# An 18th weight slot in two pieces, and slots given out in order of release, in a hybrid encoder layer

## Chip, cores and metric

One Trainium2 chip (trn2), 8 cores. All cores run the same program, each on 64 of the 512 tokens, and exchange nothing. The time is device microseconds of the slowest core.

## What is computed

One encoder layer on x (1, 512, 2048) in float32: a combined input projection, a gated convolution group (31 taps) beside a dilated-attention group of 8 heads, an output projection, and a feed-forward part of width 5632 with a 3-tap convolution.

```python
h = rmsnorm(x, norm1_g)
u = h @ w_in                                            # 2048 x 5120
a_out = conformer_conv_group(u[..., :2 * CONV_CH], ...)  # GLU, 31 taps, layernorm, swish
b_out = dilated_attention_group(u[..., 2 * CONV_CH:], ...)
x = x + concatenate([a_out, b_out]) @ w_out             # 2048 x 2048
h2 = rmsnorm(x, norm2_g)
u = depthwise_conv_seq(h2 @ w_up, ffn_dw_w, ffn_dw_b)   # 2048 x 11264
x = x + (silu(u[..., :FFN_DIM]) * u[..., FFN_DIM:]) @ w_down   # 5632 x 2048
```

## The kernel before

Every core reads all four weight matrices from HBM once, in float32. They are cut into 188 **chunks** of 512 x 512 numbers, 1 MiB each, stored as 128 rows of 8 KB, one row a partition. `chunk_plan` fixes the order in which all engines work through them: chunks 0 to 39 are the input projection, 40 to 55 the output projection (`C_OUT` = 40), 56 to 187 the feed-forward part (`C_FFN` = 56), where "up" chunks and "down" chunks alternate and the last twelve are all "down". A chunk is two **units** (halves of 128 x 1024 numbers).

Each unit passes three engines in the plan's order. ScalarE copies it, rounded, into `w_high` (`split_high`, line 527 is the helper that all its operations go through); VectorE writes the rest into `w_low` (`split_low`, line 820); TensorE multiplies, three products for each pair of tiles in the projections (lines 1127 to 1129), two in "down" (line 1371). `w_high` and `w_low` have room for 5 units. When VectorE has split the second unit of a chunk, the memory of that chunk is free again.

The memory for a raw chunk is a **slot** (8 KB a partition, `w_raw0`, `w_raw1`, ...). There are 17. The input projection uses slots 0 to 3 in turn. The other 13 lie over tensors that die on the way: slots 4 to 9 over the split tokens, 10 to 12 over the keys (`S_KEY_ROWS`, `S_KEY_HIGH`, `S_KEY_LOW`), 13 over the convolution's input, 14 and 15 over the values, 16 (`S_MIX`) over the input of the output projection. `slot_plan` gives each chunk its slot: from chunk 40 on by `SLOT_ORDER` (16 entries), from chunk 56 on by `LATER_ORDER` (17 entries) over and over.

SyncE (SP) issues all transfers, in order, from one queue. `fetch(c)` waits until the slot is free: for a slot that held a chunk before, until VectorE has split that chunk's second unit (semaphore `w_low_ready`); for one over a dead tensor, on that tensor's last reader (`unit_done`, `k_turned`, `score_made`, ...). Then it issues one DMA of 1 MiB (line 492); the last two chunks but one and the last go in two and three parts. After chunk 56 (`RESIDUAL_AFTER`) SP waits for `probs_turned` of all 8 heads and issues the load of the residual rows (line 513), and only then looks at chunk 57. A wait on SP holds up all that stands behind it.

Of the kernel before, what the change touches and what calls it, by code (L numbers as in the profile page):

```python
# [22 lines left out]
ACT = mybir.ActivationFunctionType  # L23
# [145 lines left out]
SLOTS = S_MIX + 1  # L169
SLOT_ORDER = [0, 1, 2, 4, 5, S_V_HIGH, S_V_LOW, S_CONV, 3, S_KEY_ROWS, 6, 7, 8, 9, S_KEY_HIGH, S_KEY_LOW]  # L170

LATER_ORDER = SLOT_ORDER + [S_MIX]
RESIDUAL_AFTER = C_OUT + len(SLOT_ORDER)

# [17 lines left out]
def hybrid_encoder_layer(nc, x_t, x_rows, w_in, w_out, w_up, w_down, params, consts, out):  # L192
    plan, slots = chunk_plan(), slot_plan()
    with ExitStack() as ctx:
# [11 lines left out]
        par, o = place("channel_params", [P, P_ALL], F32, 0)  # L206
        con, o = place("constants", [P, K_ALL], F32, o)
# [19 lines left out]
        raw_slots = {}  # L227
# [58 lines left out]
        up_mid, e = place("up_middle_tap", [P, 2, KC * ROWS], F32, e)  # L286
        square_out, e = place("square_out", [P, NCOL], F32, e)
# [22 lines left out]
        hid_third, _ = place("hidden_parts_third", [P, KC, 2 * ROWS], F32R, o)  # L310
        assert last <= o

# [12 lines left out]
        def raw(c):  # L325
            return raw_slots[slots[c][0]]

# [65 lines left out]
        def arrivals(c):  # L393
            return 16 * slots[c][1]
# [53 lines left out]
        def _(sp):  # L448
            def fetch(c):
# [3 lines left out]
                if before is not None:  # L453

                    sp.wait_ge(w_low_ready, splits_for(2 * before + 1))
                elif S_TOKENS <= slot < S_TOKENS + TOKEN_SLOTS:

                    sp.wait_ge(unit_done, 2 * (C_OUT - DT // KC + (slot - S_TOKENS) // 2 + 1))
                elif slot == S_KEY_ROWS:

                    sp.wait_ge(k_turned, HEADS)
                elif slot == S_CONV:

                    sp.wait_ge(conv_low_ready, 2)
                elif slot in (S_V_HIGH, S_V_LOW):

                    sp.wait_ge(pv_done, 1)
                elif slot in (S_KEY_HIGH, S_KEY_LOW):

                    sp.wait_ge(score_made, HEADS)  # L470
                elif slot == S_MIX:

                    sp.wait_ge(unit_done, 2 * C_FFN)
# [12 lines left out]
                elif c == CHUNKS - 1:  # L486

                    for arrived, at in ((last_in, slice(0, HALF)), (late_in, slice(HALF, HALF + NCOL)),
                                        (w_arrived[slot], slice(HALF + NCOL, 2 * HALF))):
                        sp.dma_start(raw(c)[:, at], w[kg, n][:, at]).then_inc(arrived, 16)  # L490
                else:
# [31 lines left out]
        def _(act):  # L523
# [5 lines left out]
            def split_high(u):  # L529
# [15 lines left out]
                activate(w_high[:, u % SPLITS, :], raw(c)[:, HALF * half:HALF * (half + 1)], ACT.Copy  # L545
# [254 lines left out]
        def _(dve):  # L800
# [13 lines left out]
            def split_low(u):  # L814
# [5 lines left out]
                v.tensor_tensor(w_low[:, u % SPLITS, :], raw(u // 2)[:, HALF * half:HALF * (half + 1)],  # L820
# [627 lines left out]
```

## Time and profile before

| | |
|---|---|
| median of 3 runs | 708.63 us |
| profiled execution | 707.1 us |
| its span (slowest core, core 4) | 705.3 us |
| spans of the 8 cores | 697.8 to 705.3 us |
| TensorE busy | 673.3 us (95%) |
| VectorE busy | 586.1 us (83%) |
| ScalarE busy | 554.2 us (79%) |
| moved by DMA | 203.91 MB, mean 289 GB/s |

A span runs from the first to the last instruction of a core; the profiled execution's own time is 1.8 us above its span. A busy TensorE says little here: the matmuls are pipelined and their ends are modelled, so a matmul that waits in the pipeline counts as busy. How the transfers fill the span has to be read by stretches.

### The profile page before, as it was taken

The numbers are of one execution on the slowest core, as the hardware profiler recorded it, in microseconds if no ns is written. First come the engines' busy times: TensorE is split into PE (matmuls) and PEld (weight loads), VectorE is DVE, ScalarE is ACT, GpSimd is POOL, SyncE is SP. The second block draws the span as 40 slices with busy tenths as digits, with TensorE's granted clock in tenths as the row PEclk, the third lists the DMA queues.
The fourth block names the chain that finished last, engine by engine and source line by source line (L and its number), as shares of the span: only waits on it lengthen the run. The fifth ranks groups of instructions, "written<-read, shape, count | busy, mean of one in ns | idle before, by whom it ended". The sixth has DMA issues, their size and how long they took to land.

```text
span 705.3 us, 8475 instructions; the slowest of 8 cores (697.8 to 705.3 us)
## 1 busy us (share of the span) xinstructions
PE 673.3 (95%) x3010; PEld 453.4 (64%) x3010; DVE 586.1 (83%) x848; ACT 554.2 (79%) x878; POOL 0.2 (0%) x4
## 2 busy tenths in 40 slices
PE   9999999999999999999989999999999889889886
PEld 5877777777778887655656666666665445445543
DVE  4578789898977645789989999999998888888985
ACT  4665968888767645679989999999997878788883
POOL 0000000000000000000000000000000000000000
PEclk9999999999999999999999999999999999999999
DMA  8996765755643899999999999999999999999992
GB/s 217 335 324 227 239 203 179 225 193 184 226 133 119 307 291 301 322 343 331 342 348 341 325 344 344 343 335 330 346 336 348 339 335 336 347 339 333 344 331 77
DMA packets 29815, 203.91 MB, mean 289 GB/s; under 512 B 3467, under 2 KB 3467, under 8 KB 6155
## 3 DMA queue, kind: packets, MB, share of 16 engines
q1 hardware_dynamic: 29773, 203.37, 86.3%
q8 instruction: 24, 0.39, 0.2%
q14 instruction: 18, 0.15, 0.1%
HBM read 202.83 MB, written 0.52 MB: 288 GB/s over the span
## 4 chain that ended last, share of the span: by engine, by line
PE 42%; DMA 29%; DVE 17%; ACT 8%; issue 3%; SPq 1%; ACTq 0%; DVEq 0%
DMA w_raw<-w_up_dram 19%; DVE w_low L820 14%; PE acc L1127 8%; PE acc L1129 8%; PE acc L1128 8%; DMA w_raw<-w_in_dram 5%; DMA w_raw<-w_down_dram 5%; ACT w_high L527 5%; PE side L1127 4%; PE side L1128 4%; PE side L1129 4%; PE acc L1371 2%; ACT up_conv L527 1%; DVE up_conv L966 1%; ACT up_middle_tap L527 1%
## 5 line engine op out<-in xcount | busy, mean ns | idle before, releaser
L820 DVE TENSOR_TENSOR w_low<-w_raw,w_high 128x1024 fp32r<-128x1024 f32 x373 | 439.1, 1220 | 85.3 <-ACT w_high L527 83.2
L527 ACT ACTIVATE w_high<-w_raw 128x1024 fp32r<-128x1024 f32 (+1 forms) x377 | 383.0, 1055 | 86.9 <-PE acc L1129 32.1
L1127 PE MATMUL side<-w_high,h_high 128*66 128x512 f32 (+1 forms) x448 | 179.0, 400 | 10.6 <-DVE w_low L820 10.3
L1128 PE MATMUL side<-w_low,h_high 128*66 128x512 f32 (+1 forms) x448 | 176.6, 394 | 0.0
L1129 PE MATMUL side<-w_high,h_low 128*66 128x512 f32 (+1 forms) x448 | 176.2, 393 | 0.0
L1127 PEld LDWEIGHTS side<-w_high,h_high 128*66 128x66 f32 (+1 forms) x448 | 62.9, 140 | 60.9 <-DVE w_low L820 25.8
L1127 PE MATMUL acc<-w_high,h_high 128*128 128x512 f32 x240 | 94.4, 393 | 0.1
L1129 PE MATMUL acc<-w_high,h_low 128*128 128x512 f32 x240 | 93.6, 390 | 0.0
L1128 PE MATMUL acc<-w_low,h_high 128*128 128x512 f32 x240 | 93.5, 390 | 0.0
L1129 PEld LDWEIGHTS side<-w_high,h_low 128*66 128x66 f32 (+1 forms) x448 | 62.9, 140 | 41.0 <-issue 0.4
L1128 PEld LDWEIGHTS side<-w_low,h_high 128*66 128x66 f32 (+1 forms) x448 | 63.0, 141 | 35.6 <-issue 0.4
L1371 PE MATMUL acc<-w_high,hidden_parts 128*128 128x512 f32 x126 | 52.8, 419 | 8.9 <-DVE w_low L820 8.9
L1127 PEld LDWEIGHTS acc<-w_high,h_high 128*128 128x128 f32 x240 | 45.1, 188 | 10.3 <-DVE w_low L820 0.6
L1129 PEld LDWEIGHTS acc<-w_high,h_low 128*128 128x128 f32 x240 | 45.0, 188 | 9.5
L1128 PEld LDWEIGHTS acc<-w_low,h_high 128*128 128x128 f32 x240 | 45.1, 188 | 9.2
L1371 PE MATMUL acc<-w_low,hidden_parts 128*128 128x512 f32 x126 | 49.9, 396 | 0.0
L527 ACT ACTIVATE tap_products<-glu_t,channel_params 128x66 f32<-128x66 f32 x120 | 31.3, 339 | 11.0 <-DVE tap_product_sum L898 9.3
L1371 PEld LDWEIGHTS acc<-w_high,hidden_parts 128*128 128x128 f32 x126 | 23.7, 188 | 24.1 <-DVE w_low L820 17.5
L527 ACT ACTIVATE up_conv<-turn,channel_params 128x64 f32<-128x64 f32 x88 | 35.5, 403 | 0.0
L527 ACT ACTIVATE up_middle_tap<-turn,channel_params 128x64 f32<-128x64 f32 x88 | 28.0, 318 | 0.0
L1371 PEld LDWEIGHTS acc<-w_low,hidden_parts 128*128 128x128 f32 x126 | 23.8, 189 | 4.4 <-issue 0.2
L885 DVE SCALAR_TENSOR_TENSOR conv<-glu_t,channel_params,conv 128x66 f32<-128x66 f32 x120 | 26.2, 279 | 0.0
(157 smaller groups left out, 567.4 us busy)
## 6 DMA issues: line engine op xcount, KB each, us to landing
w_raw<-w_up_dram SPq DMA_DIRECT2D x88, 1024.0 KB, 29.8
w_raw<-w_down_dram SPq DMA_DIRECT2D x42, 1024.0 KB, 32.4
w_raw<-w_in_dram SPq DMA_DIRECT2D x38, 1024.0 KB, 6.6
w_raw<-w_out_dram SPq DMA_DIRECT2D x16, 1024.0 KB, 8.9
x_first<-x_t_dram SPq DMA_DIRECT2D x4, 512.0 KB, 9.8
w_raw<-w_in_dram SPq DMA_DIRECT2D x4, 512.0 KB, 11.2
x_raw<-x_t_dram SPq DMA_DIRECT2D x4, 512.0 KB, 23.5
w_raw<-w_down_dram SPq DMA_DIRECT2D x3, 512.0 KB, 31.8
```

What stands on the lines that cost most here:

```text
L527: return nc.scalar.activation(*args, **kwargs)
L820: v.tensor_tensor(w_low[:, u % SPLITS, :], raw(u // 2)[:, HALF * half:HALF * (half + 1)], w_high[:, u % SPLITS, :].bitcast(F32), ALU.subtr ...
L885: ins = v.scalar_tensor_tensor(out=y, in0=src, scalar=w, in1=y, op0=ALU.mult, op1=ALU.add)
L966: v.scalar_tensor_tensor(out=y, in0=turn[:, part, QROWS * t + 2:QROWS * t + 2 + ROWS], scalar=param(P_FW + 3 * f + 2), in1=y, op0=ALU.mult ...
L1127: mm(bank, high(j), wh, start=first and j == 0, stop=False)
L1128: mm(bank, high(j), wl, start=False, stop=False)
L1129: done = mm(bank, low(j), wh, start=False, stop=last and j == KC // 2 - 1)
L1371: done = mm(acc[:, n, :], hid[i % 3][:, half + j, :], w[:, u % SPLITS, NCOL * j:NCOL * (j + 1)], start=i == 0 and half + j == 0 and w is w ...
```

## The change

- `SLOTS` becomes 18. The new slot, `S_PIECES` (number 17), is in two pieces of 4 KB a partition: one over the table of distances and log counts in the constants, the other behind the first 8 KB of `residual_rows`, over the end of `q_high` and so on to `probs`. A chunk in it is fetched with two DMAs of 512 KiB, and both add to one semaphore, so `arrivals` counts 32 for it. Its first use waits for `probs_turned` of all 8 heads. `split_high` and `split_low` take their half from the piece (`raw_half`).
- `hidden_parts_third`, which lay where the second piece needs room, moves behind `up_middle_tap`.
- The orders change: `SLOT_ORDER` has 18 entries, with slots 0 and 1 in it twice, and `LATER_ORDER` has 18. `RESIDUAL_AFTER` stays chunk 56.

```diff
--- before.py
+++ after.py
@@ -166,11 +166,13 @@
 S_TOKENS = BASE_SLOTS
 S_KEY_ROWS, S_KEY_HIGH, S_KEY_LOW, S_CONV, S_V_HIGH, S_V_LOW, S_MIX = range(
     S_TOKENS + TOKEN_SLOTS, S_TOKENS + TOKEN_SLOTS + 7)
-SLOTS = S_MIX + 1
-SLOT_ORDER = [0, 1, 2, 4, 5, S_V_HIGH, S_V_LOW, S_CONV, 3, S_KEY_ROWS, 6, 7, 8, 9, S_KEY_HIGH, S_KEY_LOW]
-
-LATER_ORDER = SLOT_ORDER + [S_MIX]
-RESIDUAL_AFTER = C_OUT + len(SLOT_ORDER)
+S_PIECES = S_MIX + 1
+SLOTS = S_PIECES + 1
+SLOT_ORDER = [0, 1, 2, 4, 5, S_V_HIGH, S_V_LOW, S_CONV, S_KEY_ROWS, 3, 6, 7, 0,
+              8, 9, S_KEY_HIGH, S_KEY_LOW, 1]
+
+LATER_ORDER = [2, 4, 5, S_V_HIGH, S_PIECES, S_V_LOW, S_CONV, S_KEY_ROWS, 3, 6, 7, 0, 8, 9, S_KEY_HIGH, S_KEY_LOW, S_MIX, 1]
+RESIDUAL_AFTER = C_OUT + 16
 
 
 def slot_plan():
@@ -204,6 +206,7 @@
             return nc.alloc_sbuf_tensor_at(name, shape, dt, offset=start + offset), -(-(offset + size) // 32) * 32
 
         par, o = place("channel_params", [P, P_ALL], F32, 0)
+        con_at = o
         con, o = place("constants", [P, K_ALL], F32, o)
         qk_gain, o = place("qk_gain", [P, 1], F32, o)
         mean_sq, o = place("mean_sq", [P, 7, 16], F32, o)
@@ -224,7 +227,7 @@
 
 
         slot_bytes = 4 * KC * NCOL
-        raw_slots = {}
+        raw_slots, raw_pieces = {}, []
 
         def place_slot(slot, offset):
             raw_slots[slot], end = place(f"w_raw{slot}", [P, KC * NCOL], F32, offset)
@@ -284,6 +287,7 @@
 
         hid_pair, e = place("hidden_parts", [P, 2, KC, 2 * ROWS], F32R, ffn_second)
         up_mid, e = place("up_middle_tap", [P, 2, KC * ROWS], F32, e)
+        hid_third, _ = place("hidden_parts_third", [P, KC, 2 * ROWS], F32R, e)
         square_out, e = place("square_out", [P, NCOL], F32, e)
         assert e <= ffn_second + slot_bytes
 
@@ -307,8 +311,11 @@
         q_low, o = place("q_low", [P, HEADS, QROWS], F32R, o)
         bias, o = place("bias", [P, S], F32, o)
         probs, o = place("probs", [P, 2, S], F32, o)
-        hid_third, _ = place("hidden_parts_third", [P, KC, 2 * ROWS], F32R, o)
         assert last <= o
+
+        for n, at in enumerate((con_at + 4 * K_DIST, last)):
+            raw_pieces.append(place(f"w_piece{n}", [P, HALF], F32, at)[0])
+        assert K_LOGN + S - K_DIST == HALF
 
         acc = ctx.enter_context(nc.psum_tensor("acc", [P, 4, S], F32))
         turn = ctx.enter_context(nc.psum_tensor("turn", [P, 2, S], F32))
@@ -324,6 +331,11 @@
 
         def raw(c):
             return raw_slots[slots[c][0]]
+
+        def raw_half(c, half):
+            if slots[c][0] == S_PIECES:
+                return raw_pieces[half][:]
+            return raw(c)[:, HALF * half:HALF * (half + 1)]
 
         def tokens(j):
 
@@ -391,7 +403,7 @@
         last_summed, last_out_ready = sem("last_summed"), sem("last_out_ready")
 
         def arrivals(c):
-            return 16 * slots[c][1]
+            return (32 if slots[c][0] == S_PIECES else 16) * slots[c][1]
 
         def splits_for(u):
 
@@ -468,6 +480,9 @@
                 elif slot in (S_KEY_HIGH, S_KEY_LOW):
 
                     sp.wait_ge(score_made, HEADS)
+                elif slot == S_PIECES:
+
+                    sp.wait_ge(probs_turned, HEADS)
                 elif slot == S_MIX:
 
                     sp.wait_ge(unit_done, 2 * C_FFN)
@@ -488,6 +503,10 @@
                     for arrived, at in ((last_in, slice(0, HALF)), (late_in, slice(HALF, HALF + NCOL)),
                                         (w_arrived[slot], slice(HALF + NCOL, 2 * HALF))):
                         sp.dma_start(raw(c)[:, at], w[kg, n][:, at]).then_inc(arrived, 16)
+                elif slot == S_PIECES:
+                    for half in range(2):
+                        sp.dma_start(raw_half(c, half), w[kg, n][:, HALF * half:HALF * (half + 1)]
+                                     ).then_inc(w_arrived[slot], 16)
                 else:
                     sp.dma_start(raw(c)[:], w[kg, n]).then_inc(w_arrived[slot], 16)
 
@@ -542,7 +561,7 @@
                 if u >= SPLITS:
 
                     act.wait_ge(unit_done, u - SPLITS + 1)
-                activate(w_high[:, u % SPLITS, :], raw(c)[:, HALF * half:HALF * (half + 1)], ACT.Copy
+                activate(w_high[:, u % SPLITS, :], raw_half(c, half), ACT.Copy
                          ).then_inc(w_high_ready, 1)
 
             def x_high(pair):
@@ -817,7 +836,7 @@
                     return
                 half = u % 2
                 dve.wait_ge(w_high_ready, splits_for(u))
-                v.tensor_tensor(w_low[:, u % SPLITS, :], raw(u // 2)[:, HALF * half:HALF * (half + 1)],
+                v.tensor_tensor(w_low[:, u % SPLITS, :], raw_half(u // 2, half),
                                 w_high[:, u % SPLITS, :].bitcast(F32), ALU.subtract).then_inc(w_low_ready, 1)
 
             def add_squares(pair):
```

SyncE's queue around the residual, before: chunks 48 to 56, the residual rows, chunk 57. The names are those of the slots (`w_raw3` is slot 3; the number after the underline is an allocation), in brackets the semaphore waited for.

```order
L492 DMA w_raw3_70<-w_out_dram 128x2048 [waits w_low_ready]
L492 DMA w_raw10_85<-w_out_dram 128x2048 [waits k_turned]
L492 DMA w_raw6_78<-w_out_dram 128x2048 [waits unit_done]
L492 DMA w_raw7_79<-w_out_dram 128x2048 [waits unit_done]
L492 DMA w_raw8_80<-w_out_dram 128x2048 [waits unit_done]
L492 DMA w_raw9_81<-w_out_dram 128x2048 [waits unit_done]
L492 DMA w_raw11_83<-w_out_dram 128x2048 [waits score_made]
L492 DMA w_raw12_84<-w_out_dram 128x2048 [waits score_made]
L492 DMA w_raw0_67<-w_up_dram 128x2048 [waits w_low_ready]
L513 DMA residual_rows_120<-x_rows_dram 66x2048 [waits probs_turned]
L492 DMA w_raw1_68<-w_up_dram 128x2048 [waits w_low_ready]
```

The same place of the changed kernel:

```order
L511 DMA w_raw10_85<-w_out_dram 128x2048 [waits k_turned]
L511 DMA w_raw3_70<-w_out_dram 128x2048 [waits w_low_ready]
L511 DMA w_raw6_78<-w_out_dram 128x2048 [waits unit_done]
L511 DMA w_raw7_79<-w_out_dram 128x2048 [waits unit_done]
L511 DMA w_raw0_67<-w_out_dram 128x2048 [waits w_low_ready]
L511 DMA w_raw8_80<-w_out_dram 128x2048 [waits unit_done]
L511 DMA w_raw9_81<-w_out_dram 128x2048 [waits unit_done]
L511 DMA w_raw11_83<-w_out_dram 128x2048 [waits score_made]
L511 DMA w_raw12_84<-w_up_dram 128x2048 [waits score_made]
L532 DMA residual_rows_121<-x_rows_dram 66x2048 [waits probs_turned]
L511 DMA w_raw1_68<-w_up_dram 128x2048 [waits w_low_ready]
```

Slots 10 and 3 have changed places, slot 0 has moved from chunk 56 to chunk 52 and slots 8, 9, 11 and 12 one chunk later; nine weight chunks still stand ahead of the residual rows, and chunk 57 (slot 1) still stands behind them.

SyncE's queue at the new slot, before: chunks 60 to 65.

```order
L492 DMA w_raw5_77<-w_up_dram 128x2048 [waits w_low_ready]
L492 DMA w_raw14_99<-w_up_dram 128x2048 [waits w_low_ready]
L492 DMA w_raw15_100<-w_up_dram 128x2048 [waits w_low_ready]
L492 DMA w_raw13_109<-w_up_dram 128x2048 [waits w_low_ready]
L492 DMA w_raw3_70<-w_up_dram 128x2048 [waits w_low_ready]
L492 DMA w_raw10_85<-w_up_dram 128x2048 [waits w_low_ready]
```

The same place of the changed kernel, where `w_piece0` and `w_piece1` are the new slot:

```order
L511 DMA w_raw5_77<-w_up_dram 128x2048 [waits w_low_ready]
L511 DMA w_raw14_99<-w_up_dram 128x2048 [waits w_low_ready]
L508 DMA w_piece0_126<-w_up_dram 128x1024 [waits probs_turned]
L508 DMA w_piece1_127<-w_up_dram 128x1024
L511 DMA w_raw15_100<-w_up_dram 128x2048 [waits w_low_ready]
L511 DMA w_raw13_110<-w_up_dram 128x2048 [waits w_low_ready]
L511 DMA w_raw10_85<-w_up_dram 128x2048 [waits w_low_ready]
```

Chunk 62 has gone into the two pieces; every chunk behind it takes the slot that the chunk before it used to take.

On ScalarE, VectorE and TensorE the sequence of operations is the same in both; only the source of 14 splits in each of the first two is named otherwise.

## Rows read from the trace of the kernel before

**Rows 1.** the page: its first line, and the transfer rate in 40 equal slices of the span

```profile
span 705.3 us, 8475 instructions; the slowest of 8 cores (697.8 to 705.3 us)
...
GB/s 217 335 324 227 239 203 179 225 193 184 226 133 119 307 291 301 322 343 331 342 348 341 325 344 344 343 335 330 346 336 348 339 335 336 347 339 333 344 331 77
```

**Rows 2.** busy time by stretch; last three columns: TensorE clock, DMA share, GB/s

```profile
262.00:265.00 3.00, 3.00 (x17) 2.39 (x16) 1.60 (x4) 1.34 (x2) 0.00 (x0) 1.00 0.48 96
265.00:279.00 14.00, 13.77 (x73) 10.68 (x72) 7.58 (x11) 7.53 (x11) 0.00 (x0) 1.00 0.99 339
279.00:282.00 3.00, 3.00 (x23) 2.34 (x22) 1.57 (x2) 1.42 (x3) 0.00 (x0) 1.00 0.61 131
282.00:287.00 5.00, 5.00 (x30) 3.53 (x29) 2.45 (x2) 3.06 (x3) 0.00 (x0) 1.00 0.98 224
287.00:300.00 13.00, 13.00 (x64) 8.22 (x63) 10.70 (x10) 9.11 (x11) 0.00 (x0) 1.00 1.00 358
300.00:500.00 200.00, 195.34 (x874) 121.79 (x873) 190.54 (x238) 184.92 (x284) 0.00 (x0) 0.99 1.00 339
500.00:680.00 180.00, 161.80 (x691) 94.39 (x689) 158.20 (x190) 149.97 (x230) 0.00 (x0) 1.00 1.00 340
680.00:684.00 4.00, 4.00 (x15) 2.48 (x15) 3.40 (x4) 3.32 (x5) 0.00 (x0) 1.00 1.00 312
684.00:688.00 4.00, 4.00 (x14) 1.78 (x12) 3.42 (x4) 3.67 (x4) 0.00 (x0) 1.00 0.98 317
```

**Rows 3.** the chain of waits from 500 us on: start, us, what

```profile
509.70 68.70 DMA w_raw<-w_up_dram x2
...
579.16 66.91 DMA w_raw<-w_up_dram x2
```

**Rows 4.** ScalarE's waits, 520 to 690 us: total, times, longest

```profile
ACT w_high L527 <- DMA w_raw<-w_up_dram: 17.6, 22, 1.5
ACT w_high L527 <- DMA w_raw<-w_down_dram: 8.5, 10, 1.5
```

**Rows 5.** SyncE's DMA issues, 258 to 300 us: start, length, what

```profile
262.24 1.95 SPq L492 DMA_DIRECT2D w_raw<-w_out_dram  x4
264.25 0.65 SPq L492 DMA_DIRECT2D w_raw<-w_up_dram  x1
279.18 0.37 SPq L513 DMA_DIRECT2D residual_rows<-x_rows_dram  x1
279.60 18.66 SPq L492 DMA_DIRECT2D w_raw<-w_up_dram  x7
```

**Rows 6.** VectorE and TensorE in order of time, the three releases

```profile
256.94 1.23 DVE L820 TENSOR_TENSOR w_low<-w_raw,w_high 128x1024 fp32r<-128x1024 f32 x1 [3.21 <-ACT w_high L527]
...
269.75 1.22 DVE L820 TENSOR_TENSOR w_low<-w_raw,w_high 128x1024 fp32r<-128x1024 f32 x1 [3.12 <-ACT w_high L527]
...
278.74 0.41 PE L1135 MATMUL turn<-constants,probs 66*128 66x66 f32 x4
```

**Rows 7.** SyncE's DMA issues, 484 to 492 us

```profile
484.84 2.62 SPq L492 DMA_DIRECT2D w_raw<-w_up_dram  x1
487.51 2.55 SPq L492 DMA_DIRECT2D w_raw<-w_down_dram  x1
490.10 2.30 SPq L492 DMA_DIRECT2D w_raw<-w_up_dram  x1
```

**Rows 8.** line 492 between 206 and 216 us: issue to landing

```profile
DMA to landing us min/median/max: 4.6/4.7/7.0
```

**Rows 9.** line 492 between 300 and 340 us: issues (ns min/median/max) and landing

```profile
L492 SPq DMA_DIRECT2D w_raw<-w_up_dram x10: 327/328/328, 300.7 to 338.3; - x10
...
DMA to landing us min/median/max: 11.1/13.1/15.4
```

**Rows 10.** line 492 between 520 and 650 us: the same

```profile
L492 SPq DMA_DIRECT2D w_raw<-w_up_dram x27: 1402/2624/6586, 523.6 to 625.3; - x27
...
DMA to landing us min/median/max: 31.6/33.8/36.5
```


## Prediction

> **What bounds the kernel now.** Four readings, from the end backwards. First the chain of waits: behind 510 us it consists almost wholly of transfers, two stretches of 68.7 and 66.9 us in "up" chunks alone [rows 3]. Second, who waits: between 520 and 690 us ScalarE, the first engine that touches a chunk, stands still 26 us for chunks that have not landed, 22 times for an "up" and 10 times for a "down" chunk [rows 4]. Third, the stretches: from 287 us to 680 us the DMA engines are busy all the time, and what they move is the same in every stretch, 339 to 340 GB/s after a first 358 [rows 2]. The page's slices say the same of the whole second half [rows 1]. The reader should see that this is one unbroken stream. It starts while the arithmetic still has work for long (up to 510 us the engines run off a stock of landed chunks), and its end sets the end of the kernel. A chunk is 1.049 MB, so it costs 1.049 / 340 = 3.08 us of that stream.
>
> So only two things can move the end: more bytes moved before the stream becomes unbroken, or another rate in it. Fourth, then, where bytes are not moved shortly before it. At full rate (339 GB/s) the three thin stretches lose [rows 2]: 262 to 265 us at 96 GB/s, 3 x (339 - 96) / 339 = 2.2 us; 279 to 282 at 131, 1.8 us; 282 to 287 at 224, 1.7 us. SyncE's issues explain the first two [rows 5]. Chunk 52 is issued only at 262.24 (its slot waits for a unit of TensorE), when the queue has just run dry. Chunk 56 goes out at 264.25; the next issue, the residual rows, comes at 279.18, since it waits for the last `probs_turned`, which TensorE gives with the transposes of 278.74 [rows 6]; chunk 57 follows at 279.60.
>
> **The change, part by part.**
>
> *Slot 0 at chunk 52.* Slot 0 is free when VectorE has split chunk 40: 256.94 + 1.23 = 258.2 us [rows 6]. So chunk 52 is issued at 258.2 in place of 262.24, 4.0 us earlier, while chunks issued before are still landing. The first hole is filled, and chunks 52 to 56 are through about 2.2 us earlier. The others keep their times: slots 8 and 9 still wait for the unit that ended at 262.2, slots 11 and 12 come right behind it, and chunk 56 goes out at about 264.
>
> *What stands behind.* The gain is lost at once. After chunk 56 SyncE still stands at the residual rows until 279.18, and chunk 57 stands behind them, though its slot 1 is free from 269.75 + 1.22 = 271.0 us [rows 6]. The same nine chunks are ahead of that wait as before. With chunk 56 through about 2.2 us earlier, the engines are only idle earlier: the second hole grows by what the first one shrank. What is late next is again chunk 57, issued at 279.6 as now. Worth: 0 us. From below and above: if some of the thin 1.7 us from 282 to 287 came from the tail of chunk 56, part of it could come back. I keep a gain of 0 to 2.2 us for the range and take 0.
>
> *Slot 10 before slot 3 (chunks 48, 49).* It lets one chunk go a microsecond or two earlier or later, while several are under way. From 265 to 279 the engines move 339 GB/s [rows 2], and the hole before it is that of chunk 52, so nothing is to be had: 0.
>
> *The 18th slot.* Its first use, chunk 62, waits for the same last `probs_turned`, 279.2 us; SyncE reaches it after the seven issues that end at 298 us now (chunk 62 is the sixth of them), so it goes out some 4 us earlier, in place of waiting for chunk 46. But from 287 us on the engines are never idle, so an earlier issue only makes the queue longer. That it is long enough already the time from issue to landing shows: 13.1 us in the median between 300 and 340 us, 4 chunks of 3.08 us, and 33.8 us after 520, 11 chunks [rows 9, 10]; the stretches with 4 and with 11 under way move the same 339 and 340 GB/s [rows 2]. And by 484 us SyncE does not wait for a slot at all: an issue takes 2.3 to 2.6 us and the next begins within 0.1 us [rows 7], where an issue took 0.33 us before [rows 9]. The queue itself is full. Slots stand free then, and the 18th is one more of them. Worth: 0.
>
> *Two transfers in place of one.* The new slot is used 7 times, so there are 7 more DMAs, with rows of 4 KB instead of 8 KB. SyncE's part is 0.33 us each while the queue is not full [rows 9]; afterwards an issue takes about 2.6 us [rows 10], 7 x 2.6 = 18 us of SyncE's time at most, against some 34 us of transfers that lie in the queue. So SyncE isn't what is late. What the half rows cost the stream is not shown by themselves. The nearest rows are the last stretches, 680 to 684 us and 684 to 688 us, where chunk 185 and then the split chunks 186 and 187 are moved: 312 and 317 GB/s against 340 [rows 2]. By 317 a chunk costs 3.31 us, 0.23 more; 7 x 0.23 = 1.6 us as the upper bound, nothing as the lower. Since the stretch just before has mostly whole rows and is no faster, the dip is not clearly the pieces' doing; I take a third, 0.5 us.
>
> A lone DMA of 1 MiB takes 4.6 to 4.7 us from issue to landing [rows 8], 1.5 us more than its 3.08 us in the stream. In the stream that part is hidden behind the transfers next to it: up to 88 "up" chunks go through at the full 340 GB/s, which leaves no room for a fixed part [rows 2]. The Trainium skill ("DMA: Bandwidth & Descriptors", Anatomy of one DMA) gives a fixed cost of about 2.0 us for each DMA beside bytes over bandwidth, and advises transfers of at least 1 MiB. By it as a sum of single costs, an estimate, 7 more DMAs would be 14 us more and the kernel would take about 723 us; the rows say that in a queue it is not paid.
>
> *The other edits.* The splits of ScalarE and VectorE read the same number of elements from another address, in the same order; `hidden_parts_third` lies elsewhere: 0.
>
> **Sum.** The profiled execution took 707.1 us, its span 705.3 [rows 1]. Span 705.3 + 0 (first hole) + 0 (18th slot) + 0.5 (pieces) = 705.8 us, an execution of 707.6 us. The median of the three runs is 1.5 us above the profiled one: 708.63 + 0.5 = 709.1 us.
>
> **Rivals.**
>
> *A: one chunk's worth is gained.* The extra slot takes 1 MiB out of the stream, or the filled first hole stays filled: 2.2 to 3.1 us less, 705.5 to 706.4 us. For it: the bound is the stream, and this is what would shorten it. Against it: the slot is free only at 279.2 us, SyncE gets to it near 291 us, and both are behind the wait that begins the stream. It would take place if chunk 57 were issued before the residual rows; it is not. 13%.
>
> *B: the pieces cost their upper bound,* 1.6 us or a little more: 710.2 to 711 us. 12%.
>
> *C: it is slower by much.* Each of the 7 extra DMAs leaves the engines idle for the 1.5 us that a lone one shows: 7 x 1.5 = 10.5 us, 719 us; by the fixed cost that the skill's page names, 723 us (2.0%). It decides if the queue is ever empty when a piece is issued, that is with under one chunk under way; 4 to 11 are [rows 9, 10]. 3%.
>
> *D: the rate itself moves with a longer queue,* because eight cores read the same HBM. 1% of rate is 4.1 us over the 410 us of the stream, either way. Against it: 339 and 340 GB/s at 4 and at 11 chunks under way. 6%, half to either side.
>
> **How the numbers follow.** The forecast, no change that can be seen (707.5 to 710 us), has 66%; A 13, B 12, C 3, D 6. The range runs from A's upper gain to B's upper end and leaves out C and the far ends of D: 705.5 to 711.5 us. Faster or slower by over 2%, 14 us (about what a measurement of this kernel can tell from no change), asks for over four chunks gained, for which nothing stands, or for C at its worst: faster 1%, slower 2%, within 2% 97%.
>
> **What would show it.** In the changed profile: chunk 52 issued at about 258 us, with the stretch from 262 to 265 at full rate; chunk 57 still issued within 0.5 us of 279.6, and the stretch from 279 to 282 thinner than now; chunk 62 out near 291 us; the stream at 339 to 340 GB/s; a longer time from issue to landing between 300 and 460 us, by about one chunk (3 us), and the same 34 us after 520, with issues of over 2 us beginning before 484; ScalarE's waits for chunks behind 520 us as long as now. The prediction is wrong if chunk 57 goes out before the residual rows, if the stretches with pieces move under 335 GB/s, or if the last chunk lands more than 2 us earlier or later, counted from 279.2 us on.

## The result, and the profile after

| | before | changed |
|---|---|---|
| median of 9 runs | 708.63 us | 710.90 us |
| lowest | 706.17 us | 709.61 us |
| ratio | | 1.0041, 95% interval 1.0029 to 1.0053 |
| profiled execution, its span | 707.1, 705.3 us | 710.9, 709.1 us |
| spans of the cores | 697.8 to 705.3 us | 701.5 to 709.1 us |

The changed kernel is slower by 0.41%, which is 708.6 x 0.0041 = 2.9 us: small, and clear of the uncertainty. The ratios in this text compare fast executions alone: three of the nine before were in a slower state of the chip (726 to 752 us), and without them the kernel before takes 707.7 us on the mean. Measured again beside experiment 14, the ratio was 1.0044 (1.0029 to 1.0060).

The page of the changed kernel: its first line, the count of DMA packets, the two splits, and the issues of whole chunks and of pieces (KB each, median us from issue to landing).

```profile
span 709.1 us, 8482 instructions; the slowest of 8 cores (701.5 to 709.1 us)
...
DMA packets 30823, 203.91 MB, mean 288 GB/s; under 512 B 3579, under 2 KB 3579, under 8 KB 8059
...
L839 DVE TENSOR_TENSOR w_low<-w_raw,w_high 128x1024 fp32r<-128x1024 f32 x359 | 424.3, 1220 | 85.5 <-ACT w_high L546 83.2
L546 ACT ACTIVATE w_high<-w_raw 128x1024 fp32r<-128x1024 f32 (+1 forms) x363 | 369.7, 1056 | 83.7 <-PE acc L1148 32.1
...
w_raw<-w_up_dram SPq DMA_DIRECT2D x81, 1024.0 KB, 30.9
...
w_piece<-w_up_dram SPq DMA_DIRECT2D x14, 512.0 KB, 29.1
```

The bytes are those of before, 203.91 MB. There are 1008 packets more (29815 before, 30823 now). The splits take 1220 and 1056 ns each, as before 1220 and 1055; the arithmetic is untouched.

Busy time by stretch on the slowest core, now core 5, against [rows 2]; the last three columns are TensorE's clock, the DMA share and GB/s.

```profile
262.00:265.00 3.00, 3.00 (x18) 2.35 (x16) 0.97 (x1) 1.34 (x2) 0.00 (x0) 1.00 0.99 306
265.00:279.00 14.00, 13.77 (x70) 10.79 (x69) 8.14 (x14) 7.53 (x11) 0.00 (x0) 1.00 0.99 355
279.00:282.00 3.00, 3.00 (x24) 2.44 (x23) 1.35 (x3) 1.34 (x2) 0.00 (x0) 1.00 0.45 183
282.00:287.00 5.00, 5.00 (x30) 3.54 (x29) 2.74 (x3) 2.51 (x3) 0.00 (x0) 1.00 0.93 264
287.00:300.00 13.00, 13.00 (x65) 8.22 (x64) 10.14 (x9) 9.50 (x10) 0.00 (x0) 1.00 0.99 304
300.00:500.00 200.00, 195.40 (x879) 121.55 (x878) 191.61 (x239) 185.29 (x285) 0.00 (x0) 1.00 0.99 337
500.00:680.00 180.00, 158.88 (x676) 91.78 (x674) 153.80 (x184) 145.29 (x225) 0.00 (x0) 1.00 1.00 337
```

Two things are to be seen. The first hole, 262 to 265 us, is filled: 306 GB/s, where it was 96. And the stream behind 300 us runs at 337 GB/s in both long stretches, where it was 339 and 340: 0.6 to 0.9% less. Over some 410 us of stream that is 2.4 to 3.6 us. The other cores show it more weakly: from 300 to 500 us the eight cores moved 339 to 341 GB/s before and move 337 to 339 now.

The stretch from 279 to 282 us, which was forecast to be thinner, is not: 183 GB/s for 131. On core 4, the core shown before, the hole has moved forward (20 GB/s from 277 to 279 us) and the refill comes sooner (388 GB/s for 224 from 282 to 287 us). From 262 to 300 us the two kernels' slowest cores moved 11.2 MB before and 11.7 MB now, so a lead of some 0.5 MB, or 1.5 us of the stream, is there at 300 us and is gone at the end.

SyncE's issues on the same core, against [rows 5]: start, length, what.

```profile
258.82 5.76 SPq L511 DMA_DIRECT2D w_raw<-w_out_dram  x4
264.63 0.69 SPq L511 DMA_DIRECT2D w_raw<-w_up_dram  x1
279.82 0.37 SPq L532 DMA_DIRECT2D residual_rows<-x_rows_dram  x1
280.23 11.83 SPq L511 DMA_DIRECT2D w_raw<-w_up_dram  x5
292.11 1.55 SPq L508 DMA_DIRECT2D w_piece<-w_up_dram  x2
```

Chunk 52 goes out at 258.82 us, chunk 56 at 264.63, the residual rows at 279.82 and chunk 57 at 280.23, in the order and at the distances of the forecast (this core runs some 0.6 us behind the one shown before: its residual rows go out at 279.82 us for 279.18); the pieces follow at 292.11, four microseconds before their turn of old. From 443 us on an issue takes 2 to 5 us. Before, three issues between 446 and 452 us took 2.1 to 2.4 us, so the queue was almost as full at that time, and the change is small.

```profile
443.17 5.59 SPq L508 DMA_DIRECT2D w_piece<-w_up_dram  x2
448.81 2.58 SPq L511 DMA_DIRECT2D w_raw<-w_down_dram  x1
```

Issue and landing at line 511 (line 492 before) between 300 and 340 us, against [rows 9]:

```profile
L511 SPq DMA_DIRECT2D w_raw<-w_up_dram x10: 327/328/328, 301.3 to 339.0; - x10
...
DMA to landing us min/median/max: 15.2/16.8/19.6
```

and between 520 and 650 us, against [rows 10]:

```profile
L511 SPq DMA_DIRECT2D w_raw<-w_up_dram x27: 1397/2735/6243, 518.3 to 633.1; - x27
...
DMA to landing us min/median/max: 30.3/32.9/36.4
```

So in the changed kernel the queue between 300 and 340 us is longer, 16.8 us for 13.1, one chunk more, and behind 520 us it is not, 32.9 against 33.8.

Last, ScalarE's waits between 520 and 690 us, against [rows 4]:

```profile
ACT w_high L546 <- DMA w_raw<-w_up_dram: 18.3, 22, 1.6
ACT w_high L546 <- DMA w_raw<-w_down_dram: 7.3, 12, 1.2
ACT w_high L546 <- DMA w_piece<-w_up_dram: 5.5, 3, 2.3
```

The three waits for pieces take 1.8 us each on the mean, the 34 for whole chunks 0.75 us each. The sum is 31.1 us for 26.1 before. That points at the cut chunks, but does not prove it: the kernel of experiment 1, which cuts none of these chunks, waits 29.1 us on its slowest core. The proof is in experiments 1, 2 and 14.

### The profile page after: what moved, and what is told of

Its sections match the earlier page's. It is cut to its first block, busy times and chain, and to the rows that moved or that the text cites. A ratio compares the mean times of both kernels' runs of the same rounds, so it can differ in the third digit from the quotient of the medians.

```text
span 709.1 us, 8482 instructions; the slowest of 8 cores (701.5 to 709.1 us)
## 1 busy us (share of the span) xinstructions
PE 673.5 (95%) x3010; PEld 453.1 (64%) x3010; DVE 586.9 (83%) x848; ACT 553.9 (78%) x878; POOL 0.2 (0%) x4
## 2 busy tenths in 40 slices
DMA packets 30823, 203.91 MB, mean 288 GB/s; under 512 B 3579, under 2 KB 3579, under 8 KB 8059
## 4 chain that ended last, share of the span: by engine, by line
PE 47%; DMA 28%; DVE 13%; ACT 8%; issue 3%; SPq 1%; ACTq 0%; DVEq 0%
DMA w_raw<-w_up_dram 19%; DVE w_low L839 11%; PE acc L1146 8%; PE acc L1148 8%; PE acc L1147 8%; DMA w_raw<-w_in_dram 5%; PE side L1146 5%; PE side L1148 5%; PE side L1147 5%; DMA w_raw<-w_down_dram 4%; ACT w_high L546 4%; PE acc L1390 3%; ACT up_conv L546 1%; DVE up_conv L985 1%; ACT up_middle_tap L546 1%
## 5 line engine op out<-in xcount | busy, mean ns | idle before, releaser
L839 DVE TENSOR_TENSOR w_low<-w_raw,w_high 128x1024 fp32r<-128x1024 f32 x359 | 424.3, 1220 | 85.5 <-ACT w_high L546 83.2
L546 ACT ACTIVATE w_high<-w_raw 128x1024 fp32r<-128x1024 f32 (+1 forms) x363 | 369.7, 1056 | 83.7 <-PE acc L1148 32.1
L1146 PE MATMUL side<-w_high,h_high 128*66 128x512 f32 (+1 forms) x448 | 178.9, 399 | 13.1 <-DVE w_low L839 13.0
L904 DVE SCALAR_TENSOR_TENSOR conv<-glu_t,channel_params,conv 128x66 f32<-128x66 f32 x120 | 26.1, 278 | 0.0
## 6 DMA issues: line engine op xcount, KB each, us to landing
w_piece<-w_up_dram SPq DMA_DIRECT2D x14, 512.0 KB, 29.1
```

Of the source, the lines that this page charges most:

```text
L546: return nc.scalar.activation(*args, **kwargs)
L839: v.tensor_tensor(w_low[:, u % SPLITS, :], raw_half(u // 2, half), w_high[:, u % SPLITS, :].bitcast(F32), ALU.subtract).then_inc(w_low_rea ...
L904: ins = v.scalar_tensor_tensor(out=y, in0=src, scalar=w, in1=y, op0=ALU.mult, op1=ALU.add)
L1146: mm(bank, high(j), wh, start=first and j == 0, stop=False)
```

## The experiments

All ratios are to the kernel before, on the same chip. "Cut" is a chunk that is fetched in two parts. The range behind a ratio is its 95% interval. "..." marks where lines of a diff are left out.

**1. The order alone.** 17 slots, in order of release, nothing cut.

```diff
-SLOTS = S_PIECES + 1
+SLOTS = S_PIECES
 ...
-LATER_ORDER = [2, 4, 5, S_V_HIGH, S_PIECES, S_V_LOW, ...]
+LATER_ORDER = [2, 4, 5, S_V_HIGH, S_V_LOW, ...]
```

> The changed kernel without its 18th slot: 17 slots, given out in order of release, slot 0 at chunk 52, no chunk in two pieces. Theory A (the pieces cost the stream, the order gains): the changed kernel's profile has chunk 57 landed 1.3 us earlier on the mean of the cores than before, and the stream from there to the last chunk 4.4 us longer (407.7 against 403.3 us); without pieces the 4.4 go and the 1.3 stay, so about 1.3 us less than before (ratio 0.998) and about 4 us less than the changed kernel. Theory B (the new order itself, or the earlier issues, make the change slower): the same as the changed kernel, 2 to 3 us more than before. The forecast on record had the order at 0: ratio 1.000.

Measured: 707.77 us, ratio 0.9998 (0.9985 to 1.0011). Theory B falls: the order costs nothing. The gain that theory A expected of the order is not there either; the forecast on record, 0 us, held. Chunk 57 does land sooner after its issue. Core 4, before (issued at 279.6 us), then the changed kernel (issued at 278.5 us), which has the same order up to there:

```profile
DMA to landing us min/median/max: 10.6/10.6/10.6
```

```profile
DMA to landing us min/median/max: 7.2/7.2/7.2
```

10.6 us have become 7.2, since the residual rows and chunk 57 now find an idle queue (20 GB/s from 277 to 279 us). On the slowest core that lead, 400 us later, cannot be told from nothing; the mean span of the eight cores is 0.7 us shorter.

**2. Seven cut chunks without the slot.** As 1, and the seven chunks that the changed kernel puts into pieces are fetched as two DMAs with rows of 4 KB, into a whole slot.

```diff
+        def parts(c):
+            return 2 if c >= 62 and (c - 62) % 18 == 0 else 1
 ...
+                elif parts(c) == 2:
+                    for half in range(2):
+                        at = slice(HALF * half, HALF * (half + 1))
+                        sp.dma_start(raw(c)[:, at], w[kg, n][:, at]).then_inc(w_arrived[slot], 16)
```

> As the order-only kernel, and chunks 62, 80, 98, ... 170 (the seven that the changed kernel fetches in pieces) are fetched as two DMAs of 512 KiB with rows of 4 KB, into one whole slot. No 18th slot. Theory A: equal to the changed kernel within 0.5 us (710.9 us, ratio 1.004 to before), since the 18th slot itself is worth nothing and the two transfers cost 0.6 us each time. Theory B (the place of the pieces in memory or the slot more is what costs): equal to the order-only kernel.

Measured: 710.98 us, ratio 1.0046 (1.0030 to 1.0061), the time of the changed kernel (1.0041 and 1.0044) without its slot. Cutting seven chunks explains the whole loss: (1.0046 - 0.9998) x 708 = 3.4 us, 0.49 each, and 3.2 us by the medians. The 18th slot and its place in memory show no effect beyond the uncertainty, about 0.15% of the time, neither way.

**3. The same seven, cut by partitions.**

```diff
-                        at = slice(HALF * half, HALF * (half + 1))
-                        sp.dma_start(raw(c)[:, at], w[kg, n][:, at]).then_inc(w_arrived[slot], 16)
+                        at = slice(P // 2 * half, P // 2 * (half + 1))
+                        sp.dma_start(raw(c)[at, :], w[kg, n][at, :]).then_inc(w_arrived[slot], 16)
```

> As the last, but the seven chunks are cut by partitions: two DMAs of 64 rows of 8 KB. Tells the number of DMAs from the length of a row. If the half rows cost: equal to the order-only kernel, ratio 0.998. If a DMA more costs, whatever its rows: equal to the kernel with seven chunks cut by columns, ratio 1.004.

Measured: 728.72 us, ratio 1.0298 (1.0273 to 1.0322). Neither expectation held, and so it does not tell rows from DMAs. It shows something else. The spans of the cores in the profiled execution:

```profile
core 0: 699.8 us, clock 0.997
core 1: 723.0 us, clock 0.995
core 2: 703.1 us, clock 0.995
core 3: 716.4 us, clock 0.993
core 4: 699.6 us, clock 1.000
core 5: 720.3 us, clock 0.992
core 6: 699.7 us, clock 0.995
core 7: 725.2 us, clock 0.990
```

Here the odd cores take 716 to 725 us and the even ones 700 to 703. But which cores pay changes from one execution to the next. Take the cores in pairs of neighbours (0 and 1, 2 and 3, 4 and 5, 6 and 7): in five executions the two of a pair lie 2 to 31 us apart, and the slower one is the odd core in 9 of 20 cases. Core 0 and then core 7 from 300 to 500 us:

```profile
300.00:500.00 200.00, 194.91 (x876) 121.14 (x874) 191.71 (x241) 185.64 (x286) 0.00 (x0) 1.00 1.00 346
```

```profile
300.00:500.00 200.00, 192.88 (x867) 118.99 (x865) 188.22 (x232) 180.14 (x274) 0.00 (x0) 1.00 1.00 319
```

The DMA engines are busy all the time on both, yet one moves 346 GB/s and the other 319. In this stretch the pairs move 346 and 316, 337 and 329, 347 and 317, 345 and 319 GB/s, 662 to 666 in sum; before it was 679 to 682. So each pair loses 2 to 3%, and one of its cores bears most of it or all. Why a cut by partitions does this is open.

**4. The residual rows later.** As 1, with the wait for the residual rows behind chunk 58.

```diff
-RESIDUAL_AFTER = C_OUT + 16
+RESIDUAL_AFTER = C_OUT + 18
```

> As the order-only kernel, and the residual rows are loaded behind chunk 58 instead of chunk 56, so chunk 57 goes out at about 271 us and chunk 58 at about 278 us, ahead of the wait for the last transposed probabilities. Theory A (the stream's start is held back by that wait): the stretches from 279 to 287 us fill up, 1.8 to 3.5 us less than the order-only kernel, 3 to 5 us less than before (ratio 0.993 to 0.996). Rival: the residual rows or something else in that stretch limits the engines anyway (224 GB/s at full busy share from 282 to 287 us), and it is under 1 us less than the order-only kernel.

Measured: 706.84 us, ratio 0.9985 (0.9970 to 0.9999), 0.9 us less than 1: on the rival's side. The intervals of 1 and 4 overlap, so the gain over 1 is likely and not shown. The place of the wait was read rightly. SyncE's issues of core 4 (chunks 56 to 58, the residual rows, chunk 59 on), and its stretches:

```profile
262.94 15.21 SPq L511 DMA_DIRECT2D w_raw<-w_up_dram  x3
278.54 0.37 SPq L532 DMA_DIRECT2D residual_rows<-x_rows_dram  x1
283.61 14.01 SPq L511 DMA_DIRECT2D w_raw<-w_up_dram  x5
```

```profile
279.00:282.00 3.00, 3.00 (x19) 2.06 (x19) 1.57 (x2) 1.43 (x3) 0.00 (x0) 1.00 0.86 287
282.00:287.00 5.00, 5.00 (x30) 3.53 (x29) 3.04 (x3) 2.66 (x4) 0.00 (x0) 1.00 0.94 249
287.00:300.00 13.00, 13.00 (x64) 8.27 (x63) 10.76 (x10) 9.51 (x10) 0.00 (x0) 1.00 0.95 316
300.00:500.00 200.00, 195.02 (x876) 121.20 (x874) 191.67 (x241) 185.61 (x286) 0.00 (x0) 1.00 1.00 339
```

From 279 to 282 us the engines now move 287 GB/s for 131. Against experiment 1 on the same core (224, 233 and 318 GB/s in the first three stretches) these stretches move 0.24 MB more, 0.7 us of the stream, which fits the 0.9 us. But chunk 59 still goes out only at 283.6 us, when its slot is released, and the stretches behind are thinner than before: 316 GB/s from 287 to 300 us, where [rows 2] has 358. So most of the lead is given back while chunk 59 waits for a slot. This is the place where a slot more could be worth something.

**5. How the cost of a cut grows.** On the kernel before, all 88 "up" chunks are cut as in 2, with the condition `plan[c][0] in ("up_gate", "up_value")`.

> The kernel before (17 slots, its own orders), but each of the 88 up chunks is fetched as two DMAs of 512 KiB with rows of 4 KB out of the same 8 KB rows in HBM. Measures the cost of a cut chunk by itself: the changed kernel's pieces took 3.8 us of the stream where a whole chunk takes 3.1, so 88 x 0.65 = 57 us more than before, about 765 us, if the cost is one of the stream and adds up. If it is one of the single place (the neighbours, the new slot), far less.

Measured: 725.95 us, ratio 1.0248 (1.0230 to 1.0267). That is 17.6 us, 0.20 each. So cut chunks cost time without the new slot too, but far less than 0.65 us each.

**6. The same, from whole blocks in HBM.** `w_up` is stored so that each half of a chunk is one block.

```diff
+    return np.ascontiguousarray(w.reshape(kgs, ns, P, 2, HALF).transpose(0, 1, 3, 2, 4))
 ...
+                        sp.dma_start(raw(c)[:, at], w[kg, n, half]).then_inc(w_arrived[slot], 16)
```

> As the last, with w_up stored in HBM so that each half of a chunk is one block of 512 KiB: still two DMAs with rows of 4 KB. If the half rows cost because HBM is read with gaps: no more than before (708 us). If rows of 4 KB or the second DMA cost as such: the same as the last, about 765 us.

Measured: 715.78 us, ratio 1.0108 (1.0091 to 1.0124), 7.6 us. Over half of the cost of 5 was the gaps in HBM, that is, that each DMA skips every second 4 KB; what is left is 0.09 us a chunk.

**7. One DMA of 256 rows of 4 KB** from the same blocks.

```diff
+                    sp.dma_start(raw(c)[:].rearrange("p (h n) -> p h n", n=HALF),
+                                 w[kg, n].rearrange("h p n -> p h n")).then_inc(w_arrived[slot], 16)
```

> w_up stored as in the last, but each up chunk is one DMA of 1 MiB, made of 256 rows of 4 KB. If the second DMA costs: as before, 708 us. If the length of a row costs (each row a fixed time on its engine): the same as with two DMAs, about 765 us; 88 chunks x 8 rows more on each engine x 0.068 us (two rows of 4 KB take 0.45 us in the changed kernel where one of 8 KB takes 0.382) = 48 us.

Measured: 716.08 us, ratio 1.0112 (1.0095 to 1.0129), equal to 6 within the uncertainty. So the second DMA costs nothing that can be seen, even 88 times, though the one DMA also reads the two blocks in turn, row by row. What is left is most likely the price of the rows of 4 KB, which 6 and 7 share; but both also share the new layout of `w_up`, and no run has that layout with rows of 8 KB.

**8. One slot less.** As 1, without `S_MIX` in `LATER_ORDER`.

> The order-only kernel with one slot less (16: without the one over the input of the output projection, first used at chunk 74). Theory (the number of slots is not what limits the stream once it flows): the same time as the order-only kernel, ratio 1.000 within 0.0015. If each slot is worth a chunk of the stream: 3.1 us more, ratio 1.0044.

Measured: 708.39 us, ratio 0.9995 (0.9980 to 1.0011). With 16 or 17 slots the time is the same, and with 17 or 18 too, as 2 and the changed kernel show (both with seven cut chunks).

**9. The pieces used once.** As 4, with the two pieces for chunk 59 alone.

```diff
-SLOTS = S_PIECES
+SLOTS = S_PIECES + 1
 ...
-            slot = LATER_ORDER[(c - C_OUT - len(SLOT_ORDER)) % len(LATER_ORDER)]
+            at = c - C_OUT - len(SLOT_ORDER)
+            slot = S_PIECES if at == 1 else LATER_ORDER[(at - (at > 1)) % len(LATER_ORDER)]
```

> As the kernel that loads the residual rows behind chunk 58 (ratio 0.9985), and the two pieces are used once, for chunk 59, right behind the residual rows (issued near 279 us in place of 284); every later chunk takes the slot that the one before it had. There the stream still thins out for want of a free slot (chunk 62 lands 302.3 us on the mean, though chunk 57 lands 283.7). Theory (a slot is worth something only there): another 1 to 2.5 us less, ratio 0.995 to 0.997, one cut chunk costing 0.5 us. Rival (the lead melts away again as that of chunk 57 did, 5.9 us at chunk 57 and 1.7 us at the end): within 0.5 us of 0.9985.

Measured: 706.21 us, ratio 0.9963 (0.9946 to 0.9979), and once more, in the run with experiment 15:

> The kernel that uses the pieces once (residual rows behind chunk 58, pieces for chunk 59 alone), again, beside the last on the same chip: ratio 0.9963 as before.

0.9969 (0.9955 to 0.9984). It is faster than both kernels, than the one before by 0.3 to 0.4%. SyncE's issues of core 4: the residual rows, the pieces, chunk 60 on.

```profile
276.58 0.36 SPq L533 DMA_DIRECT2D residual_rows<-x_rows_dram  x1
276.99 1.08 SPq L509 DMA_DIRECT2D w_piece<-w_up_dram  x2
281.65 16.77 SPq L512 DMA_DIRECT2D w_raw<-w_up_dram  x6
```

The pieces stand 0.4 us behind the residual rows, where chunk 59 waited 5 us in 4. From 287 to 300 us this core now moves 362 GB/s, where it moved 316 in 4. That the slot itself adds to 4 is likely, but the intervals of 4 and 9 overlap.

**10. The pieces in repeated use.** The changed kernel, with `RESIDUAL_AFTER = C_OUT + 18` and `S_PIECES` second in `LATER_ORDER`, for chunk 59 and seven later ones.

> The changed kernel with the residual rows behind chunk 58 and the two pieces from chunk 59 on, used 8 times. Theory: the time of the kernel that uses them once plus 7 x 0.44 = 3.1 us, about the time of before (ratio 0.999 to 1.001). If the repeated use costs nothing here: equal to the kernel that uses them once.

Measured: 709.26 us, ratio 1.0003 (0.9984 to 1.0022). The seven later uses cost (1.0003 - 0.9963) x 708.8 = 2.8 us, 0.4 each, and nothing of it comes back.

**11. Twenty-one lone cuts.** As 2, for every sixth chunk from 62.

> The order-only kernel with 21 chunks (62, 68, ... 182) fetched in two halves with rows of 4 KB. Seven cost 0.44 us each (3.1 us), 88 of 188 cost 0.20 us each (17.5 us). If a lone cut chunk among whole ones always costs 0.44: 21 x 0.44 = 9.3 us, ratio 1.013. If the cost falls with their number: 21 x 0.2 to 0.3 = 4.2 to 6.3 us, ratio 1.006 to 1.009.

Measured: 721.26 us, ratio 1.0178 (1.0157 to 1.0198): 0.0180 x 708 = 12.7 us over 1, 0.61 each. As in 3 the cost is uneven: in each of the five executions, one core of every pair takes 7 to 14 us longer than the other.

**12. All cut, and three runs of seven.** As 2, once for chunks 57 to 185, once for 62 to 68, 102 to 108 and 142 to 148.

> The order-only kernel with every chunk from 57 to 185 fetched in two halves with rows of 4 KB: 129 cut chunks in one run. If the cost is paid where cut and whole chunks meet (0.5 us a run): under 1.5 us more than the order-only kernel, ratio 1.000 to 1.002. If each cut chunk costs by itself, at the 0.20 us of the kernel with 88: 26 us more, ratio 1.036; at 0.6 us: 77 us, 1.11.

> The order-only kernel with 21 cut chunks as in the kernel with 21 lone ones, but in three runs of seven neighbours (62 to 68, 102 to 108, 142 to 148). If the cost is paid at the meeting of cut and whole: 3 x 0.5 = 1.5 us, ratio 1.002. If by the number of chunks: 12.6 us as the lone ones, ratio 1.018.

Measured: 728.33 us, ratio 1.0282 (1.0249 to 1.0314), and 716.81 us, 1.0121 (1.0090 to 1.0152). The idea that the cost is paid only where cut and whole chunks meet falls: the three runs cost 0.0123 x 708 = 8.7 us, not 1.5. The stream with all chunks cut, on its slowest core:

```profile
300.00:500.00 200.00, 191.52 (x856) 117.28 (x854) 186.00 (x231) 177.96 (x273) 0.00 (x0) 1.00 1.00 326
500.00:680.00 180.00, 153.80 (x646) 86.42 (x645) 147.27 (x172) 139.21 (x211) 0.00 (x0) 1.00 1.00 327
```

**13. 18 slots and all cut.** As 10, with every chunk from 57 to 185 cut.

> The changed kernel's 18 slots with the residual rows behind chunk 58, the pieces used for chunk 59 and every 18th from there, and every chunk from 57 to 185 cut in halves, so that the pieces' chunks have only neighbours of their own kind. If cutting throughout is free: the time of the kernel that uses the pieces once, or 0.5 us less, ratio 0.996. If it is not: slower than before.

Measured: 729.42 us, ratio 1.0295 (1.0254 to 1.0335), as with 17 slots: nothing is to be had this way.

The cost of one cut chunk with rows of 4 KB out of rows of 8 KB, each (ratio less that of its own base) x 708. The uncertainty follows from the intervals of both ratios. The last column does the same with the mean span of the eight cores in place of the time of the slowest:

| cut | kernel of | us in all | us each | us each, mean of the cores |
|---|---|---|---|---|
| 7, lone | 2 | 3.4 | 0.49 ± 0.20 | 0.44 |
| 21, lone | 11 | 12.7 | 0.61 ± 0.08 | 0.49 |
| 21, in three runs | 12 | 8.7 | 0.41 ± 0.11 | 0.40 |
| 88 | 5 | 17.6 | 0.20 ± 0.02 | 0.18 |
| 129 in a row | 12 | 20.1 | 0.16 ± 0.02 | 0.16 |
| 7, lone, from blocks | 14 | 0.2 | 0.03 ± 0.19 | 0.17 |

On the mean of the cores, lone cuts and runs of seven cost nearly the same. About half of the difference between 0.61 and 0.41 us is that lone cuts burden one core of a pair more than the other, and the slowest core counts.

**14. The seven lone ones from blocks.** As 2, and each half of these seven chunks is stored as one block of 512 KiB (the last line of the table).

```diff
+        w[kg, n] = w[kg, n].reshape(P, 2, HALF).transpose(1, 0, 2).reshape(P, KC * NCOL)
 ...
-                        sp.dma_start(raw(c)[:, at], w[kg, n][:, at]).then_inc(w_arrived[slot], 16)
+                        sp.dma_start(raw(c)[:, at], w[kg, n][P // 2 * half:P // 2 * (half + 1), :].rearrange(
+                            "q (a m) -> (q a) m", m=HALF)).then_inc(w_arrived[slot], 16)
```

> The kernel with seven cut chunks in whole slots (ratio 1.0046), but these seven are stored in HBM so that each half is one block of 512 KiB. If the gaps in HBM are what a lone cut chunk pays for: half of the 3.1 us or more gone, ratio 1.002 or below. If it is the meeting of 4 KB rows with 8 KB rows in the same stream: the same, 1.004.

Measured: 708.37 us, ratio 1.0001 (0.9987 to 1.0015), beside 1.0044 (1.0029 to 1.0060) of the changed kernel itself, of which was expected:

> The changed kernel as it is, beside the last on the same chip: ratio 1.0041.

The loss of the slowest core is gone, and the stream is back at its rate, here on that core:

```profile
300.00:500.00 200.00, 195.42 (x879) 121.48 (x878) 191.44 (x236) 185.01 (x284) 0.00 (x0) 1.00 1.00 339
500.00:680.00 180.00, 161.74 (x692) 95.18 (x691) 158.79 (x192) 150.71 (x232) 0.00 (x0) 1.00 1.00 339
```

The number of DMAs and the length of their rows are those of 2; only the place of the halves in HBM differs. So what the seven lone cuts pay for is that each of their DMAs reads 4 KB out of every 8 KB. A small rest may stay: on the mean of the cores 1.2 us of 3.1 are left, with an uncertainty of about 0.7.

**15. All together.** As 10, with its eight chunks in blocks.

> The changed kernel with the residual rows behind chunk 58, the pieces for chunk 59 and every 18th from there (8 uses, ratio 1.0003 so far), and these eight chunks stored in HBM so that each half is one block. If the gaps are what the pieces cost: the 3 us go, ratio 0.995 to 0.997, as the kernel that uses the pieces once. If the place of the pieces or their number costs too: above 0.998.

Measured: 705.04 us, ratio 0.9986 (0.9970 to 1.0002), on the chip where 9 gave 0.9969. It lies between 10 and 9, and its interval reaches both expectations. Beside it on the same chip, 9 had 704.01 us, 1.0 us less (± 0.7). So a rest of about 1 us stays with the seven later uses, the size of the rest in 14; whether the rows of 4 KB or the place of the pieces cause it is open.

## Why the prediction was off

The likeliest case, no change that can be seen, is wrong: the kernel is slower by 2.9 us, clear of the noise. The measured 710.9 us lies in the range (705.5 to 711.5) and within B (710.2 to 711, 12%), but that is luck in part. B adds 1.6 us or a little more, and the pieces cost 3.4, twice as much. The number fits because the forecast started from 708.63 us, the median of three runs, and the kernel before takes 707.7 us on the mean of six. Of the other rivals, A gains nothing from order or slot (0.9998; 1.0041 against 1.0046), C asks for 10.5 us, and D, a longer queue as the cause, falls with experiment 2, which has the loss without the slot.

- **What bounds the kernel: right.** The end is set by one stream of transfers: what slows the stream slows the kernel (2, 5, 12), and 16, 17 and 18 slots give the same time (8, 1, 2).
- **Slot 0 at chunk 52, worth 0: right.** Issued at 258.8 us, hole filled, ratio of the order alone 0.9998. The step behind it, that the second hole grows by as much, is right only in part. On core 4 the hole does grow: from 277 to 282 us it loses 3.0 us of the full rate, for 1.9 before. But chunk 57 then lands 3.4 us sooner after its issue, so the gain is not lost at once, as the forecast says; it fades over the stream on the slowest core. On core 5 the stretch from 279 to 282 us is not thinner at all.
- **The 18th slot, worth 0: right.** Two kernels with the same cuts, one with the slot and one without, have 1.0041 and 1.0046. The queue grew by one chunk at 300 to 340 us and by none behind 520 us.
- **Two transfers in place of one, 0.5 us: the step that failed.** The mechanism stood in the text, its size was wrong: 3.4 us (2 against 1), and its upper bound of 1.6 was half of that. The bound came from 684 to 688 us, where the split chunks 186 and 187 stand at the end of a queue that runs dry, and of it a third was taken by judgement. No row of before shows a cut chunk between whole ones in the full stream. And the term was thought of as rows and DMAs; the half rows of an 8 KB row in HBM, read in two passes, were not priced, and they are nearly all of it: 0.2 us is left once the halves are blocks (14). That the second DMA as such is free in a queue was read rightly: one DMA or two for each of 88 chunks, 1.0112 and 1.0108. The Trainium skill ("DMA: Bandwidth & Descriptors", Anatomy of one DMA — SWDGE (gpsimd) path) gives the fixed cost of about 2.0 us for a DMA issued from GpSimd; here SyncE issues them, and in these two runs nothing of that size appears.
- **"The stream at 339 to 340 GB/s": wrong.** 337 on the slowest core. Two more of the forecast's signs answered: ScalarE's waits behind 520 us are 31.1 us for 26.1, and the last chunk lands some 419 us after the issue of the residual rows, where it was 416.6 (slowest cores), so past the 2 us that were set as the limit.
- **What is behind the wait for the residual rows: right in place, too large in size.** Moving the wait is worth 0.9 us against 1, not the 2.2 to 3.1 of rival A, as chunk 59's slot is the next thing that is late.

Open is why one of 7 or 21 cut chunks costs about three times as much as one of 129, on the mean of the cores too (0.40 to 0.49 against 0.16 us). Two things were tried, the meeting of kinds and the number of chunks, and neither gives the table above by itself.

## What to carry to other kernels

When a kernel ends on an unbroken stream of transfers, look for the worth of a further buffer where the stream still has holes: here one use there goes with the only gain (0.3 to 0.4%), and seven later uses gave none. Find the hole, and look at what stands in the issuing queue ahead of it, before looking for memory. If a buffer has to be in two pieces, store its data in two blocks too: the second DMA shows no cost, but reading every second 4 KB does. For seven such chunks it removes most of some 3 us. And price whatever changes the way in which the bounding stream is read by an experiment of its own.

## What was not expected of the hardware

- Cutting seven chunks by partitions, 64 and 64, costs 3.0%, 21 us, about six times the cut by columns, and one core of each pair of neighbours pays most of it, not always the same one; on the mean of the eight cores it is 12 us. The Trainium skill ("DMA: Bandwidth & Descriptors", Rules for kernel authors) says that two transfers to disjoint halves of the partitions go one after the other and that it isn't worth it. The runs agree that it isn't, and here it is much worse than no gain.
- A DMA share of 1.00 does not mean that the engines are at their limit: at this share core 0 moved 346 GB/s and core 7 319 in experiment 3. The rates of the two cores of a pair add up to nearly the same, 662 to 666 GB/s, in all four pairs. That the two share a limit fits this; it is argued from these sums, and no experiment shows it.
- Reading half rows slows a stream in a way that depends on its company: 0.6 us for each of 21 lone chunks, 0.16 us for each of 129 in a row. Once the halves are blocks, seven cost the slowest core nothing that can be seen, and 88 cost 0.09 us each.
